# A hybrid decoder layer on eight cores: a new order of work between the head and the loop, two more staging slots, and the first query weights in halves

### What is the reference?

```python
def hybrid_layer(x, p, s0, pos, w_in, w_out, norm_pre, norm_post, sgu_w, sgu_b, sgu_ln,
                 ret_gn, w_ple_proj, w_ple_gate):
    h = rms_norm(x, norm_pre)
    z = h @ w_in                                   # 1024 -> 7 blocks of 512: su sv sg q k v rg
    ...
    su, sv = jax.nn.gelu(z[..., :o1]), jax.nn.gelu(z[..., o1:o2])
    ...
    a_out, v_rows = spatial_gating(su, sv, sgu_w, sgu_b, sgu_ln)
    a_out = jax.nn.silu(sg) * a_out
    q = rotary(rq, pos)
    k = rotary(rk, pos) * (RET_DK ** -0.5)
    o, s_final = retention(q, k, rv, s0)           # chunks of 128, state carried on
    ...                                            # group norm of o over each head
    b_out = jax.nn.silu(rg) * o
    mix = jnp.concatenate([a_out, b_out], axis=-1) @ w_out          # 1024 x 1024
    x = x + rms_norm(mix, norm_post)
    x = x + jax.nn.sigmoid(x @ w_ple_gate) * (p @ w_ple_proj)       # 1024 x 1024, 256 x 1024
    return x, s_final, v_rows
```

### Which lines change?

The table of pieces gives other slots and other casting engines to `w_out` and `w_ple_gate`, with two new slots, 10 and 11, which are the four rotary temporaries joined in pairs; tile 4's query and key rotation swap the pair that they use (`rt`). The first piece of the query weights is loaded as two transfers of 256 KB and cast in two instructions, and TensorE begins with the first half. From the last blocks of the head to tile 4's gate the orders of SyncE, TensorE, ScalarE, VectorE and GpSimd are changed. The arithmetic stays the same.

```diff
@@ -51,9 +51,9 @@
         PIECES.append(("in_" + _b, _c, [0, 1, 2, 3, 4, 5, 6, 8, 9][len(PIECES) % 9] if (_b, _c) != ("sg", 3) else 3, IN_BY[_b][_c]))
 PIECES.append(("ws", 0, 5, "D"))
 for _k in range(8):
-    PIECES.append(("out", _k, [6, 8, 9, 3, 5, 6, 4, 8][_k], "AAADADAD"[_k]))
+    PIECES.append(("out", _k, [6, 9, 8, 4, 3, 5, 6, 9][_k], "AAAADDAD"[_k]))
 for _k in range(8):
-    PIECES.append(("gate", _k, [3, 5, 6, 4, 7, 3, 6, 4][_k], "PA"[_k % 2]))
+    PIECES.append(("gate", _k, [4, 11, 5, 3, 6, 10, 4, 11][_k], "ADDAPPAA"[_k]))
 for _k in range(2):
     PIECES.append(("ple", _k, 7 - 4 * _k, "A"))
@@ -70,7 +70,7 @@
     _uses[_s] = _uses.get(_s, 0) + 1
     STG_USE.append(_uses[_s])
-SEMS = ("ident cf mask ropeC ropeM ropeT gbr gln gpost wsb pst0 pst1 xst vout spo sqA sqB "
+SEMS = ("stgq castQ ident cf mask ropeC ropeM ropeT gbr gln gpost wsb pst0 pst1 xst vout spo sqA sqB "
         "xt z_q z_k z_v z_sv z_su z_rg z_sg qk sc u o sgu mixtr out x1tr gate ple qp us "
         "sq tab vb qkTa sva sua rga sga sbf mixTa sq2 x1Ta x1D x1D0 x1D1 x1D2 x1D3 qkD qkD4 mixD mixDE2 mixDE3 mixE mixTd th castA castP "
         "identb xtD rab bns ln svn vx scd S gns gagg ot bias mixa bt xs x1 yg y castD qm vm usd "
@@ -126,6 +126,11 @@
     return 8 + 2 * (p - 4) + (b == "k")
+def rt(n):
+
+    return 2 * ((n + (n in (8, 9))) % 2)
+
+
 def mix_n(p):
     return p if p < 2 else 2 if p == 4 else 3 + p - (NPOS - 2)
@@ -189,7 +194,7 @@
             return stack.enter_context(nc.psum_tensor("ps_" + name, list(shape), dt))
         sem = {n: stack.enter_context(nc.semaphore(n)) for n in SEMS}
-        d_stg = [stack.enter_context(nc.semaphore("d_stg%d" % i)) for i in range(10)]
+        d_stg = [stack.enter_context(nc.semaphore("d_stg%d" % i)) for i in range(12)]
         d_x = [stack.enter_context(nc.semaphore("d_x%d" % i)) for i in range(5)]
         d_rp = [stack.enter_context(nc.semaphore("d_rp%d" % i)) for i in range(5)]
         d_y = [stack.enter_context(nc.semaphore("d_y%d" % i)) for i in range(5)]
@@ -226,7 +231,8 @@
         VBb = [sb("vb%d" % i, [128, 512], BF16) for i in range(2)]
         VHb = [sb("vh%d" % i, [128, 512], BF16) for i in range(2)]
         SCb = [sb("sc%d" % i, [128, 4, 128], BF16) for i in range(2)]
-        TMP = [sb("tmp%d" % i, [128, 512]) for i in range(8)]
+        TMPA = sb("tmpa", [128, 2048])
+        TMP = [TMPA[:, i * 512:(i + 1) * 512] for i in range(4)] + [sb("tmp%d" % i, [128, 512]) for i in range(4, 8)]
         BA = [sb("ba%d" % i, [128, 1024]) for i in range(2)]
         Sst = sb("Sst", [128, 4, 128])
         Sbf = [sb("Sbf%d" % i, [128, 4, 128], BF16) for i in range(2)]
@@ -261,7 +267,7 @@
         wpf = wple[:].rearrange("p k n -> p (k n)").bitcast(F32)
         wsf = wsTs[:].rearrange("p k n -> p (k n)").bitcast(F32)
         stg = [stage[:, i * 1024:(i + 1) * 1024] for i in range(4)] + [xst[:], BA[0][:], BA[1][:], SU23[:]]
-        stg += [wgf[:, 0:1024], wgf[:, 1024:2048]]
+        stg += [wgf[:, 0:1024], wgf[:, 1024:2048], TMPA[:, 0:1024], TMPA[:, 1024:2048]]
         stb = stage[:].bitcast(BF16)
         X4 = stage[:, 0:1024]
@@ -330,7 +336,7 @@
         def gate_free(e, c):
             if c < 4:
-                n, k = CAST[PI["out", 7 if c < 2 else 2]]
+                n, k = CAST[PI["out", 2 if c < 2 else 7]]
                 e.wait_ge(sem[n], k)
             elif c < 6:
                 e.wait_ge(sem["mixb"], 4)
@@ -381,7 +387,7 @@
                 elif p == 6:
                     e.wait_ge(sem["xTc"], 2)
                 elif p == 5:
-                    weights(PI["gate", 7])
+                    weights(PI["gate", 6])
                 e.dma_start(out=xst[:], in_=xT_d[T[p].t]).then_inc(sem["xst"], 16)
             def load_p(p):
@@ -442,8 +448,10 @@
             e.dma_start(out=cf[:, 0:CF_ONE], in_=cf_d[:, 0:CF_ONE]).then_inc(sem["ident"], 16)
             for p in range(4):
                 load_x(p)
-            for c in range(2):
-                piece(PI["in_q", c])
+            for k in range(2):
+                e.dma_start(out=stg[0][:, k * 512:(k + 1) * 512], in_=w_in[k * 128:(k + 1) * 128, COL["q"] * 512:COL["q"] * 512 + 512]
+                            ).then_inc(d_stg[0] if k else sem["stgq"], 16)
+            piece(PI["in_q", 1])
             load_rope(0)
             for c in range(2, 4):
                 piece(PI["in_q", c])
@@ -452,40 +460,42 @@
                     piece(PI["in_" + b, c])
                 if b == "v":
                     e.dma_start(out=cf[:, CF_ONE:CF_LATE], in_=cf_d[:, CF_ONE:CF_LATE]).then_inc(sem["cf"], 16)
-            for s in (4, 1, 2, 0):
+            for s in (0, 1, 2, 4):
                 weights(IN_LAST[s])
-                if s == 1:
-                    load_xT(4)
+                if s == 0:
+                    load_x(4)
                 elif s == 2:
                     load_rope(4)
-                elif s == 0:
-                    load_x(4)
+                elif s == 4:
+                    load_xT(4)
             piece(PI["ws", 0])
             e.dma_start(out=cf[:, CF_LATE:CF_W], in_=cf_d[:, CF_LATE:CF_W]).then_inc(sem["mask"], 16)
-            for k in range(6):
+            for k in range(3):
                 piece(PI["out", k])
             e.wait_ge(sem["xTc"], 1)
-            for k in range(6, 8):
+            for k in range(3, 8):
                 piece(PI["out", k])
-            for k in range(3):
-                piece(PI["gate", k])
+            piece(PI["gate", 0])
+            e.wait_ge(sem["rot"], rot_n(4, "q") + 1)
+            piece(PI["gate", 1])
+            piece(PI["gate", 2])
             qD(4)
+            piece(PI["gate", 3])
+            piece(PI["gate", 4])
             kD(4)
-            piece(PI["gate", 3])
+            piece(PI["gate", 5])
             mixD(2)
             mixE(2)
-            e.wait_ge(sem["mixa"], 4)
-            for k in range(4, 6):
-                piece(PI["gate", k])
+            piece(PI["gate", 6])
+            piece(PI["gate", 7])
+            load_p(0)
+            load_p(1)
             mixD(3)
             mixE(3)
-            for k in range(6, 8):
-                piece(PI["gate", k])
+            e.wait_ge(sem["mixa"], 4)
+            piece(PI["ple", 0])
             x1D(0)
-            for k in range(2):
-                piece(PI["ple", k])
-            load_p(0)
-            load_p(1)
+            piece(PI["ple", 1])
             x1D(1)
             load_xT(5)
             load_rope(5)
@@ -594,18 +604,25 @@
             def z_chunk(b, cc, tiles, banks):
                 nb = COL[b]
+                if b == "q" and cc == 0:
+                    e.wait_ge(sem["castQ"], 1)
+                    for p in tiles:
+                        if p == 0:
+                            e.wait_ge(sem["gpost"], 1)
+                        elif p == 2:
+                            e.wait_ge(sem["gln"], 1)
+                        elif p == 3:
+                            e.wait_ge(sem["ropeC"], 1)
+                        e.wait_ge(sem["xtD"], p + 1)
+                        e.matmul(out=banks[p], lhsT=T[p].A[:, 0, :], rhs=win[:, 0, nb * 512:(nb + 1) * 512], start=True, stop=False)
+                    weights(PI["in_q", 0])
+                    for p in tiles:
+                        e.matmul(out=banks[p], lhsT=T[p].A[:, 1, :], rhs=win[:, 1, nb * 512:(nb + 1) * 512], start=False, stop=False)
+                    return
                 weights(PI["in_" + b, cc])
                 for p in tiles:
                     if cc == 0:
-                        if b == "q":
-                            if p == 0:
-                                e.wait_ge(sem["gpost"], 1)
-                            elif p == 2:
-                                e.wait_ge(sem["gln"], 1)
-                            elif p == 3:
-                                e.wait_ge(sem["ropeC"], 1)
-                            e.wait_ge(sem["xtD"], p + 1)
-                        elif b == "k":
+                        if b == "k":
                             e.wait_ge(sem["xtD"], 4)
                         elif b == "sv":
                             e.wait_ge(sem["rab"], rot_n(p, "q") + 1)
@@ -859,9 +876,10 @@
             e.wait_ge(sem["S"], 3)
             state(3)
             z_chunk("sg", 0, all4, bank_a)
+            z_chunk("sg", 1, all4, bank_a)
             e.wait_ge(sem["ot"], 1)
             o(3, G[0])
-            for cc in range(1, 4):
+            for cc in range(2, 4):
                 z_chunk("sg", cc, all4, bank_a)
             weights(PI["ws", 0])
@@ -1197,7 +1215,10 @@
             sq(1)
             sq(2)
             sq(3)
-            cast("in_q", 0)
+            e.wait_ge(sem["stgq"], 16)
+            e.activation(out=win[:, 0, COL["q"] * 512:COL["q"] * 512 + 512], in_=stg[0][:, 0:512], func=AF.Copy).then_inc(sem["castQ"], 1)
+            e.wait_ge(d_stg[0], 16)
```

(79 more changed lines are left out.)

### Where does the old version spend its time?

The page is one execution under the profiler, slowest core; times in us unless marked ns, Lnnn a source line. Parts: engine busy times, 40 slices in busy tenths (PEclk is TensorE's granted clock), DMA queues, the critical chain, the costliest instruction groups (busy, mean ns, idle before and its releaser), DMA issues.

```text
span 399.1 us, 8043 instructions; the slowest of 8 cores (392.4 to 399.1 us)
## 1 busy us (share of the span) xinstructions
PE 376.6 (94%) x2185; PEld 184.9 (46%) x2227; DVE 298.1 (75%) x653; ACT 223.6 (56%) x377; POOL 219.1 (55%) x314
## 2 busy tenths in 40 slices
PE   5899998999799989989999999999999999999994
PEld 4544454444244445434454544444444445445541
DVE  2766768968687676858686787879696969788776
ACT  3556677684623845647374546565565555762543
POOL 0456867994476466654748182645536272818520
PEclk9999999999999999999999999999999999999999
DMA  6999998999999985758586468967685865721202
GB/s 175 318 327 287 325 290 270 280 276 262 234 166 227 261 160 145 132 103 163 143 149 143 114 185 228 204 181 201 156 233 143 224 175 137 195 72 47 79 2 106
DMA packets 72283, 75.01 MB, mean 188 GB/s; under 512 B 45360, under 2 KB 52272, under 8 KB 72240
## 3 DMA queue, kind: packets, MB, share of 16 engines
q1 hardware_dynamic: 69936, 72.41, 69.2%
q0 software_dynamic: 2304, 2.10, 4.3%
HBM read 52.60 MB, written 13.63 MB: 166 GB/s over the span
## 4 chain that ended last, share of the span: by engine, by line
PE 60%; DMA 14%; DVE 9%; issue 6%; SPq 4%; POOL 2%; ACT 2%; DVEq 0%; POOLq 0%; ACTq 0%
PE ps_z L651 28%; PE ps_g L797 10%; PE ps_g L770 8%; DMA s_ba<-w_in 7%; PE ps_g L813 2%; DMA s_pst<-pT 2%; SPq L357 2%; DMA s_stage<-w_gate 2%; PE ps_g L1019 2%; DMA s_xt<-s_vx 1%; DVE s_ba L1516 1%; DMA s_xt<-s_qk 1%; DMA s_stage<-s_stage 1%; DVE s_stat L1475 1%; PE ps_z L797 1%
## 5 line engine op out<-in xcount | busy, mean ns | idle before, releaser
L651 PE MATMUL ps_z<-s_win,s_xt 128*128 128x512 bf16 x654 | 150.1, 379 | 0.9
L651 PEld LDWEIGHTS ps_z<-s_win,s_xt 128*128 128x128 bf16 x672 | 64.5, 98 | 72.2
L797 PE MATMUL ps_g<-s_wgate,s_xt 128*128 128x512 bf16 x202 | 47.7, 379 | 3.4 <-DVE s_ba L1516 2.8
L1797 POOL TENSOR_TENSOR s_stat<-s_stat 128x4 f32<-128x4 f32 x17 | 4.6, 272 | 65.5 <-DVE s_stat L1479 65.5
L770 PE MATMUL ps_g<-s_wout,s_xt 128*128 128x512 bf16 x156 | 36.1, 379 | 2.0 <-DMA s_xt<-s_vx 1.8
L1189 ACT ACTIVATE s_ba<-ps_g 128x1024 f32<-128x1024 f32 x14 | 14.3, 1022 | 39.2 <-PE ps_g L797 39.2
L1167 ACT ACT_TABLE_LOAD x27 | 34.6, 1283 | 0.5
L797 PEld LDWEIGHTS ps_g<-s_wgate,s_xt 128*128 128x128 bf16 x208 | 19.5, 98 | 25.8 <-issue 4.6
L1526 DVE SCALAR_TENSOR_TENSOR s_ba<-s_ba,ps_g 128x1024 f32<-128x1024 f32 x15 | 18.3, 1220 | 16.2 <-ACT s_ba L1189 16.2
L1783 POOL TENSOR_TENSOR s_vh<-s_vb,s_cf 128x512 bf16<-128x512 bf16 x15 | 23.7, 1582 | 10.9 <-ACT s_vb L1123 10.9
L1155 ACT ACTIVATE s_xt<-s_xst,s_cf 128x128 bf16<-128x128 f32 x88 | 26.8, 388 | 0.5 <-DMA s_xst<-xT 0.5
(11 more groups left out here) (268 smaller groups left out, 751.9 us busy)
## 6 DMA issues: line engine op xcount, KB each, us to landing
s_x<-x SPq DMA_DIRECT2D x16, 512.0 KB, 5.1
yp<-s_x SPq DMA_DIRECT2D x14, 512.0 KB, 3.7
s_stage<-w_in SPq DMA_DIRECT2D x13, 512.0 KB, 13.0
s_xst<-xT SPq DMA_DIRECT2D x13, 512.0 KB, 6.1
s_ba<-w_in SPq DMA_DIRECT2D x6, 512.0 KB, 13.3
s_wgate<-w_in SPq DMA_DIRECT2D x6, 512.0 KB, 13.8
s_stage<-st SPq DMA_DIRECT2D x10, 256.0 KB, 5.8
ss_out<-s_stage SPq DMA_DIRECT2D x10, 256.0 KB, 4.8
```

The costliest lines, as they stand in the source:

```text
L651: m = e.matmul(out=Z[n % 2], lhsT=T[p].A[:, k, :], rhs=win[:, k, nb * 512:(nb + 1) * 512], start=(k == 0), stop=(k == 7))
L797: m = e.matmul(out=bank, lhsT=c.A[:, k, :], rhs=wgate[:, k, n * 512:(n + 1) * 512], start=(k == 0), stop=(k == 7))
```

### What were the times without the change?

| | before |
|---|---|
| median of 3 runs | 397.9 us (397.55 to 399.98) |
| the profiled execution's own time | 400.65 us |
| span of its slowest core (core 2) | 399.1 us (the 8 cores: 392.4 to 399.1) |
| busy in the span: PE / DVE / ACT / POOL | 376.6 (94%) / 298.1 (75%) / 223.6 (56%) / 219.1 (55%) us |
| PE busy in 0 to 20 us | 13.82 us of 20 |
| PE busy in 20 to 100 us | 76.82 us of 80 |
| PE busy in 100 to 110 us | 7.02 us of 10 |
| PE busy in 110 to 140 us | 29.73 us of 30 |
| PE busy in 200 to 300 us | 99.18 us of 100 |
| DMA engines' mean busy share, 15 to 30 us | 1.00, 0.99, 1.00 in steps of 5 us |

### What was expected?

TensorE was taken to bound the kernel, so only its idle time before the loop could be saved: 397.9 - 2.5 - 0.2 - 0.5 + 0.5 = 395.2 us, with a range of 392.8 to 398.3.

### Faster or slower?

Slower: a run takes 1.1% more time than it did.

| | before | changed |
|---|---|---|
| median time | 398.2 us | 403.47 us |
| ratio to the kernel before | | 1.0114 (95% interval 1.0079 to 1.0149) |
| profiled execution: own time, span of the slowest core | 400.65, 399.1 us | 405.87, 404.0 us |
| first output projection starts, median of 8 cores | 84.85 us | 82.31 us |
| fourth per-layer projection starts, median of 8 cores | 122.70 us | 125.60 us |

Runs in which the cores of one die ran at a lower clock throughout are in the medians and not in the ratios. The forecast was 395.2 us, and the time came out over its range. The last four lines of the table are read from the starts of the matmuls on every core: the change wins 2.5 us ahead of the output projection, loses 5.4 us behind it, and the loop takes what it took on the median core.

What follows compares the result with a forecast made beforehand.

Steps and rivals of the forecast that it cites:

- The gap at the first gates: TensorE's two waits at the first two gates for VectorE's normalization of tiles 2 and 3: about 2.5 of 2.8 us removed.
- The half microsecond for two casts that VectorE does ahead of tile 4's state: Before the output projection: two gate pieces cast ahead of tile 4's state, delaying half of that projection, may cost 0.5 us.
- Head and middle: Halved first cast in the head saves some 0.2 us; moved casts may save 0.5 us of small waits, 45 to 75 us.
- The rival that I named: Late gate piece holds VectorE, thus TensorE, 3 us and more; old gap returns; about 400.5 us; over 1% slower: chance 0.08.

Runs made afterwards that it cites:

- everything put back: Changed kernel with the old tail order, tile 4's state and the transposes first, tile 1's scale ahead of GpSimd's casts: 1.0012 times the kernel before.

### Why was the prediction wrong?

**The main cause.** The change made the kernel 1.1% slower (1.0114, 1.0079 to 1.0149) mainly because VectorE's group-norm statistics of tile 4 were put behind tile 2's normalization. GpSimd's scale for tile 3 stands behind the work that uses these statistics, so it came late, and with it tile 3's normalization, the free accumulator of the second gate, and all that follows. In the trace of the changed kernel's slowest core GpSimd stood idle for 4.32 us for those statistics, and VectorE had stood idle for 2.65 us before tile 2's normalization, with the statistics behind it. With this one move put back the kernel took 1.0035 times the kernel before (1.0003 to 1.0067); with the whole old order of that tail on VectorE and GpSimd 1.0031 (1.0004 to 1.0059). The mean span of the eight cores over the executions behind the ratios says the same with less scatter: 394.6 to 394.7 us before, 397.8 with the change, 395.5 with the one move put back, 394.7 with the old tail. With that move put back tile 3's normalization ran 1.65 us earlier at the same start of the first gate, and the wait before the second gate, 1.3 to 1.9 us, was gone on every core. The rest of the tail's loss is tile 4's values, put behind tile 3's normalization: with them still there a wait of 1.0 us before the third gate stayed. The Trainium skill's page Perfetto Trace Analysis, in its section on the Tensor Engine Instruction, says that ACT, DVE and GPSIMD are strictly first in, first out; the trace agrees: ScalarE's squares of tile 3 ended at 106.07 us, but GpSimd's work on their scale began only at 107.94, behind tile 4's group-norm work from 106.49 on, and the scale was ready at 108.8 us.

**The gap at the first gates, forecast to give 2.5 of 2.8 us.** This is the step that failed. The prediction counted the new order, tile 1's and 2's normalization ahead of tile 4's work, as part of the gain. It followed the chain right to the first gate: ScalarE's squares of tile 2 no longer waited for a cast, and that gate started without the wait of 1.9 us. It did not follow it to the second. One gate of 3.5 us and one per-layer projection of 0.9 us later, TensorE waits for the next normalization, and that one depends on the order on two engines, which I had read only as "tile 2 ahead of tile 4". There the change had made a wait of 1.3 to 1.9 us and, before the third gate, one of 1.3 us. The 2.8 us were also those of the slowest core; on the eight cores the kernel before waited 1.1 to 2.8 us there, 1.7 in the median. So 1.7 us in the median were traded for 2.6 to 3.2. It is the step that turned the sign.

**The half microsecond for two casts that VectorE does ahead of tile 4's state.** This term of the sum had its sign right and its size wrong: TensorE's wait for the state was 1.4 to 2.0 us on all cores, three to four times as long. But with the state ahead of the casts the kernel still took 1.0107 (1.0077 to 1.0137): the wait moved on to the transposes of tile 2 (from 1.9 to 3.2 us on one core). The price of the casts is hidden under that of the transposes, 0.5 to 2.4 us on the cores, which was missing from the sum: they stand on SyncE behind gate pieces that the change asks for earlier, and with the transposes put ahead of those pieces no core waited for them any more. With both orders put back it was 1.0077 (1.0046 to 1.0109), and the waits stood at VectorE's normalizations, 5.3 us of them on one core. So these two orders are a smaller part of the loss.

**Head and middle, forecast to give 0.7 us.** They gave more. The first output projection started 2.1 to 2.5 us earlier (84.4 and 84.9 us in two profiles of the kernel before, 82.3 in both of the changed one). The halves of the first query piece did nearly as forecast: the first matmul of the queries moved from 15.5 and 15.0 us (medians of the cores in the two profiles) to 14.2 and 13.9, and the third piece stopped TensorE again, so that at the first transposes of the queries, near 45 us, 0.4 to 0.6 us were left where 0.2 was forecast. Between 45 and 80 us came the rest: TensorE was busy 33.9 to 35.0 of the 35 us on the eight cores, against 32.8 to 33.6 before. The waits of 0.7 us for GpSimd's scaled values and of 0.3 to 0.4 us for the spatial weights, which every core had, are gone. Which of the moved casts and reordered instructions did it was not tried one by one. That term was 0.5 us in the sum and should have been 1.6 to 2.1. It may also be part of the trouble, as TensorE came 2.1 to 2.5 us earlier to work for which the other engines and the DMA engines were not ready; no run separates that.

**TensorE's clock, not in the sum.** On four of eight cores the 16 matmuls of tile 2's projection took 5.3 to 6.4 us instead of 3.61; on the slowest core the granted clock was 0.50 of full speed from 95 to 98.5 us, behind waits of 1.6 and 1.9 us. The Trainium skill's page TensorE: Matmul & The Clock Gate, in the section What's actually happening, gives 1.2 GHz for the idle and 2.4 GHz for the busy engine; the 0.50 and 1.00 of this trace agree. The kernel before had it on one core of eight in each of two profiles, so it is not new, but more cores meet it, and the time is that of the slowest. In the second profile of the changed kernel it was two of eight, and that kernel was still slower; with only the group-norm statistics put back it was four of eight again, at 1.0035. So it adds to the loss and isn't the main cause.

**The rival that I named** was a late gate piece that holds VectorE by 3 us and more, with 400.5 us. That did not happen: VectorE's two casts did not wait for their pieces on any core. The side was right and the mechanism was not.

**What stays open.** With the old tail the profiled execution passed the fourth per-layer projection at 120.6 us, ahead of the 122.1 and 122.7 us of the kernel before, and yet its times had a median of 399.2 us. The profiled execution was the fastest of ten, 397.36 us, with its slowest core at 395.4 us; over the ten the slowest core took 397.4 us. The recorded spans of all cores answer a part of it. In every execution behind the ratios the time is longer than the slowest core's span by 1.5 to 1.6 us for the kernel before and by 1.9 to 2.0 us for the changed kernel and everything made from it, so about 0.35 us lie outside the spans. And the slowest core lies farther above the mean of the eight: 2.0 to 2.4 us for the kernel before, 2.7 with the old tail, 3.1 with everything put back, 3.5 with the change as it was. With everything put back (1.0012, 0.9982 to 1.0042) the mean core took 394.1 us, 0.6 less than the 394.7 of the kernel before, and the slowest 397.2 against 397.1. So the 2.1 to 2.5 us of the head came off the mean core by 0.6 us only; a part was lost to waits that came back at the next link, and the rest to the spread of the cores and outside the spans. What makes these two longer is not shown. Nor is it shown why putting the group-norm statistics back gave about 3 us of the time and 2.3 us of the mean span, where the wait that it removed is 1.3 to 1.9 us.

### What carries over to other kernels?

When an order is changed on several engines at once, follow the chain past the gap that it is meant to close, to the next two or three uses of the same accumulator or buffer, and look at each engine for what now stands ahead of the instruction in the chain: a wait for another engine there costs as much as work. A stretch that starts earlier is only won if the transfers and the other engines start earlier too; removing one wait at a time can then show next to nothing, as putting the state first did here (1.0107 against 1.0114). A wait that a profile shows on the slowest core should be read on the others too before it goes into a sum: the 2.8 us of the gates were 1.7 in the median. And one profiled execution can lie 2 us off its kernel's median, so a small gain at a mark inside it needs a second profile, or the spans of all cores in every execution beside it, which scatter less than the time of the slowest.

### What did the runs show of the hardware?

TensorE's granted clock fell to 0.50 although no single wait before it was longer than 1.9 us on the changed kernel's slowest core, and the two waits were parted by 2.3 us of matmuls; on the kernel before it fell on one core after a wait of 2.25 us. Waits as long did not always bring it: another core of the same execution waited 1.7 and 2.1 us at the same two places and kept the full clock. With tile 4's state put ahead of the casts, five of eight cores had the lower clock, behind waits for transposes of 0.8 to 2.4 and 1.8 to 3.2 us. It cost 1.7 to 2.75 us a core in the changed kernel (5.30 to 6.36 us for 16 matmuls instead of 3.61), and 1.6 to 2.6 us with the state put ahead.
